# Two weight units side by side at the start of a stage, direct high halves, and SSM outputs one unit later

**Profile.** One profiled execution on the slowest core, in us unless ns is written; L12 is line 12 of the kernel. 1 busy time (PEld: TensorE's weight loads), 2 busy tenths in 40 slices (PEclk: granted clock), 3 DMA queues, 4 the chain that ended last, 5 costly groups with the idle time before them and its releaser, 6 DMA issues.

```text
span 1521.4 us, 18158 instructions
## 1 busy us (share of the span) xinstructions
PE 1445.2 (95%) x6682; PEld 1121.7 (74%) x6686; DVE 637.5 (42%) x1124; ACT 829.4 (55%) x1157; POOL 203.5 (13%) x235
## 2 busy tenths in 40 slices
PE   3999999999999999999999999899989999999994
PEld 2886776666668878888888886677767888888883
DVE  4883326545634335555235244755333210212124
ACT  5642846566655556666446466654567554535331
POOL 0120110000001111111111111110101111111111
PEclk9999999999999999999999999999999999999997
DMA  7896774544447878888878898654566887888871
GB/s 249 193 175 142 165 167 103 119 106 102 100 113 200 194 175 181 197 199 187 202 176 197 202 213 185 144 130 121 132 145 139 191 205 174 202 188 189 194 150 56
DMA packets 77602, 251.13 MB, mean 165 GB/s; under 512 B 15568, under 2 KB 16720, under 8 KB 77392
## 3 DMA queue, kind: packets, MB, share of 16 engines
q0 software_dynamic: 32544, 118.50, 43.3%
q1 hardware_dynamic: 44544, 128.37, 28.2%
q10 hardware_dynamic: 432, 3.15, 0.6%
HBM read 128.09 MB, written 3.41 MB: 86 GB/s over the span
## 4 chain that ended last, share of the span: by engine, by line
PE 88%; DVE 5%; ACT 3%; DMA 2%; issue 1%; SPq 1%; POOLq 0%; POOL 0%; DVEq 0%; ACTq 0%
PE pg L471 25%; PE pg L473 25%; PE pg L472 25%; PE ps L616 1%; PE py L679 1%; DMA toep<-k_dram 1%; PE px L633 1%; PE py L635 1%; DVE x_lo L1266 1%; PE ps L751 1%; PE ps L582 1%; PE ps L577 1%; PE ps L761 1%; PE ps L626 1%; DMA w_lo<-w_raw 1%
## 5 line engine op out<-in xcount | busy, mean ns | idle before, releaser
L471 PE MATMUL pg<-x_hi,w_hi 128*128 128x512 f32 x1184 | 474.7, 401 | 12.3 <-DVE x_lo L1266 11.6
L472 PE MATMUL pg<-x_lo,w_hi 128*128 128x512 f32 x1184 | 463.4, 391 | 0.0
L473 PE MATMUL pg<-x_hi,w_lo 128*128 128x512 f32 x1184 | 463.3, 391 | 0.0
L439 POOL DMA_DIRECT2D w_lo<-w_raw x226 | 194.8, 862 | 1277.0 <-ACT w_lo L853 1250.9
L852 ACT ACTIVATE w_hi<-w_raw 128x1024 fp32r<-128x1024 f32 x226 | 237.5, 1051 | 134.7 <-PE pg L473 113.1
L471 PEld LDWEIGHTS pg<-x_hi,w_hi 128*128 128x128 f32 x1184 | 223.8, 189 | 69.1 <-issue 12.3
L472 PEld LDWEIGHTS pg<-x_lo,w_hi 128*128 128x128 f32 x1184 | 223.9, 189 | 47.4 <-issue 3.0
L473 PEld LDWEIGHTS pg<-x_hi,w_lo 128*128 128x128 f32 x1184 | 223.7, 189 | 47.4
L853 ACT ACTIVATE w_lo<-w_raw 128x1024 fp32r<-128x1024 f32 x226 | 236.4, 1046 | 0.0
L473 PE MATMUL pg<-act_hi,w_lo 128*128 128x512 f32 x432 | 170.2, 394 | 0.0
L472 PE MATMUL pg<-act_lo,w_hi 128*128 128x512 f32 x432 | 170.2, 394 | 0.0
(11 more groups left out here) (260 smaller groups left out, 1493.8 us busy)
## 6 DMA issues: line engine op xcount, KB each, us to landing
w_raw<-weights SPq DMA_DIRECT2D x226, 512.0 KB, 4.7
w_lo<-w_raw POOLq DMA_DIRECT2D x226, 512.0 KB, 5.7
hid<-x SPq DMA_DIRECT2D x4, 512.0 KB, 5.6
hid<-x ACTq DMA_DIRECT2D x1, 2048.0 KB, 11.6
out<-hid SPq DMA_DIRECT2D x8, 256.0 KB, 2.0
u_dram<-hid SPq DMA_DIRECT2D x4, 256.0 KB, 7.4
pairs<-u_dram SPq DMA_DIRECT2D x8, 128.0 KB, 9.2
cst<-consts SPq DMA_DIRECT2D x1, 514.0 KB, 7.8
```

The costliest lines, as they stand in the source:

```text
L439: pool.dma_start(w_lo[:, s], w_raw[:, s], accum_op=ALU.add).then_inc(lo_in[s], 16)
L471: pe.matmul(bank[:], wh, xh(k), start=n == 0, stop=False)
L472: pe.matmul(bank[:], wh, xl(k), start=False, stop=False)
L473: last = pe.matmul(bank[:], wl, xh(k), start=False, stop=n == len(ks) - 1)
```

**Old kernel.**

| what | before |
|---|---|
| time, median of 3 runs | 1523.81 us (1522.82 to 1524.82) |
| time of the profiled execution | 1523.17 us |
| its span | 1521.4 us |
| mean granted TensorE clock | 0.985 |
| TensorE busy | 1445.2 us (95%) |
| ScalarE busy | 829.4 us (55%) |
| VectorE busy | 637.5 us (42%) |
| share of the chain of waits: TensorE, VectorE, ScalarE, DMA | 88%, 5%, 3%, 2% |
| TensorE waiting for `x_lo` in the products of line 471 | 11.6 us in 8 waits, the longest 5.5 |
| TensorE waiting for the `toep` transfer | 1.4 us, once |

**Computes.**

```python
# first block
xn = rmsnorm(h, norm1_gain)
q, k, v, u, gates = split(xn @ w_in)
o = diff_attention(rope(rmsnorm(q)), rope(rmsnorm(k)), v, lam)
y = s5_layer(u)                      # state space: chunk inputs, scan, chunk outputs
g = gelu(y); s = g * sigmoid(g @ w_glu + b_glu)
h = h + (sigmoid(gates_a) * (o @ w_attn_proj) + sigmoid(gates_s) * (s @ w_ssm_proj)) @ w_out
up = causal_dwconv(rmsnorm(h, norm2_gain) @ w_up)
h = h + (silu(gate) * val) @ w_down
# second block
m = hybrid_mixer(rms_norm(h, mix_norm_pre))
h = h + rms_norm(m, mix_norm_post)
a = relu(rms_norm(h, mlp_norm_pre) @ w_ff_in)
h = h + rms_norm((a * a) @ w_ff_out, mlp_norm_post)
```

**Change tried.**

- `side_by_side` runs two units with k outermost, into both `pg` banks. It takes units u0 and u1 at the start, and ff0 and ff1 where the second MLP begins; there the statistic of each k goes ahead of its six products.
- The high halves for norm2, norm3 and norm4 are made by ScalarE straight from `hid` times the gain; the low halves by one VectorE instruction from `hid`, the gain and the high half, with no `nrm` tile between.
- The SSM outputs go behind the last of the first gates in place of the last but one. Their turns go behind k of head 0, and q of head 0 stands ahead of glu; v of head 0 moves between glu and ssm. GELU and the high halves of g follow ScalarE's k eviction and the weight split of q.

```diff
-    u += [("k", 0), ("glu", 0), ("glu", 1), ("q", 0)] + [("ssm", n) for n in range(4)] + [("v", 0)]
+    u += [("k", 0), ("q", 0), ("glu", 0), ("glu", 1), ("v", 0)] + [("ssm", n) for n in range(4)]
...
+            def side_by_side(names, xh, xl, first_split, ahead_of=None):
+
+                for name in names:
+                    u, o = UNIT[name], TILE[name]
+                    pe.wait_ge(lo_in[u % RING], 16 * (u // RING + 1))
+                    if o >= 2:
+                        pe.wait_ge(pg_free[o % 2], o // 2)
+                for k in range(KT):
+                    if ahead_of is not None:
+                        ahead_of(k)
+                    pe.wait_ge(xlo_done, first_split + k + 1)
+                    for name in names:
+                        s, bank = UNIT[name] % RING, pg[TILE[name] % 2]
+                        wh, wl = w_hi[:, s, k, :], w_lo[:, s, k, :]
+                        pe.matmul(bank[:], wh, xh(k), start=k == 0, stop=False)
+                        pe.matmul(bank[:], wh, xl(k), start=False, stop=False)
+                        last = pe.matmul(bank[:], wl, xh(k), start=False, stop=k == KT - 1)
+                        if k == KT - 1:
+                            last.then_inc(tile_done, 1)
...
-                      10: [lambda: chunk_outputs(0), lambda: chunk_outputs(1)],
-                      11: [lambda: output_turns(0), lambda: output_turns(1)]}
-            for t in range(SSM_T):
-                named(("u", t), XH, XL, first_split=SPLIT["norm1"] if t == 0 else None)
-                if t == 0:
-                    input_turns()
+                      11: [lambda: chunk_outputs(0), lambda: chunk_outputs(1)]}
+            side_by_side([("u", 0), ("u", 1)], XH, XL, SPLIT["norm1"])
+            input_turns()
+            for t in range(2, SSM_T):
+                named(("u", t), XH, XL)
...
             named(("k", 0), XH, XL)
+            output_turns(0)
+            output_turns(1)
+            named(("q", 0), XH, XL)
             for m in range(SSM_T):
                 glu(m)
-            named(("q", 0), XH, XL)
+            named(("v", 0), XH, XL)
             kq_sums(0, "k", 0)
             for n in range(4):
                 ssm(n)
-            named(("v", 0), XH, XL)
             kq_sums(0, "q", 1)
...
+                        if a == 0 and stat_n == 6:
+                            side_by_side([(ups[0], 0), (ups[0], 1)], XH, XL, SPLIT[split_in], stat5)
+                            a = 2
...
-                split_hi("norm2", m, x_hi[:, m], nrm[:, m % 2])
+                put(act.activation(x_hi[:, m], hid[:, m], ACT.Copy, scale=par("norm2", m)), xhi_done)
...
-                if k >= 2:
-                    act.wait_ge(xlo_done, SPLIT["norm4"] + k - 1)
-                put(act.activation(nrm[:, k % 2], hid[:, k], ACT.Copy, scale=par("mlp_pre", k)), gained)
+                put(act.activation(x_hi[:, k], hid[:, k], ACT.Copy, scale=par("mlp_pre", k)), xhi_done)
                 square(5, k, hid[:, k])
-                act.wait_ge(gained, k + 1)
-                put(act.activation(x_hi[:, k], nrm[:, k % 2], ACT.Copy), xhi_done)
...
-            def scaled(group, m, gain, last=KT - 1):
-
-
-                put(ts(nrm[:, m % 2], hid[:, m], par(gain, m), ALU.mult), src_done)
-                for k in ([m - 1] if m > 0 else []) + ([m] if m == last else []):
-                    split_lo(SPLIT[group] + k, x_lo[:, k], nrm[:, k % 2], x_hi[:, k])
+            def gained_lo(group, k, gain):
+
+                dve.wait_ge(xhi_done, SPLIT[group] + k + 1)
+                put(stt(x_lo[:, k], hid[:, k], par(gain, k), x_hi[:, k].bitcast(F32), ALU.mult, ALU.subtract), xlo_done)
```

More of the change, by code:

```diff
@@ L124 @@
 _o = 0
-for _n, _w in (("norm1", 8), ("s", 4), ("mix", 8), ("norm2", 8), ("act", FF1), ("norm3", 8), ("rec", 4),
-               ("act2", FF2)):
+for _n, _w in (("norm1", 8), ("s", 4), ("mix", 8), ("act", FF1), ("rec", 4), ("act2", FF2)):
     SRC[_n] = _o
@@ L323, in build @@
         sq_done, sq_read, rstd_ready = sem("sq_done"), sem("sq_read"), sem("rstd_ready")
-        sq5_read, gained = sem("sq5_read"), sem("gained")
+        sq5_read = sem("sq5_read")
         lane_act, lane_dve, lam_dve = sem("lane_act"), sem("lane_dve"), sem("lam_dve")
@@ L722, in ffn @@
                                 first = i == 0 and n == 0
-                                named((up, i), XH, XL, first_split=SPLIT[split_in] if first else None,
-                                      ahead_of=stat5 if first and stat_n == 6 else None)
+                                named((up, i), XH, XL, first_split=SPLIT[split_in] if first else None)
                     else:
@@ L952, in _ @@
                     act.activation(rstd[:], px[:], ACT.Copy).then_inc(px_free, 1)
-                if n == 10:
+                if n == 11:
                     for half in range(2):
@@ L962, in _ @@
                             ins.then_inc(ps_free[SUSE[use] % 2], 1)
[L963 to L974, removed]
             act.dma_start(rtab[:], rope).then_inc(r_landed, 16)
@@ L1025, in _ @@
             kq_out(0, "k", 0, "kg")
+            ahead(("q", 0))
+            for half in range(2):
+                use = ("yt", half)
+                bank = ps_ready(act, use)
+                for t in range(2):
+                    ins = act.activation(y5[:, 2 * half + t].rearrange("p (c s) -> p s c", s=STEP),
+                                         bank[:, t].rearrange("p (s c) -> p s c", c=NCH), ACT.Gelu_apprx_tanh)
+                ins.then_inc(ps_free[SUSE[use] % 2], 1)
+            ps_read(act, ("yt", 0))
+            ps_read(act, ("yt", 1))
+            for t in range(SSM_T):
+                put(act.activation(g_hi[:, t], y5[:, t], ACT.Copy), xhi_done)
+            kq_out(0, "q", 1, "qg")
             for m in range(SSM_T):
@@ L1028, in _ @@
             ln_and_exp()
-            ahead(("q", 0))
+            ahead(("v", 0))
             for m in range(SSM_T):
                 split_hi("s", m, s_hi[:, m], y5[:, m])
-            kq_out(0, "q", 1, "qg")
+            free(act.activation(v_raw[:], done(("v", 0)), ACT.Copy), ("v", 0))
             head_root(("ssq_k", 0), 0, C_EPS, 1.0 / 64, rs_k)
@@ L1035, in _ @@
                 ahead(("ssm", n))
-            ahead(("v", 0))
-            free(act.activation(v_raw[:], done(("v", 0)), ACT.Copy), ("v", 0))
             head_root(("ssq_q", 0), 1, C_EPS64, 1.0, rs_q)
@@ L1130, in _ @@
                             square(3, m, hid[:, m])
-                            split_hi("norm3", m, x_hi[:, m], nrm[:, m % 2])
+                            put(act.activation(x_hi[:, m], hid[:, m], ACT.Copy, scale=par("mix_pre", m)), xhi_done)
             act.dma_start(lru_b[:], lru_w).then_inc(l_landed, 16)
@@ L1613, in _ @@
                 add_squares(2, m - 1)
-                scaled("norm2", m, "norm2")
+                if m > 0:
+                    gained_lo("norm2", m - 1, "norm2")
+            gained_lo("norm2", KT - 1, "norm2")
             root_ready(2)
@@ L1653, in _ @@
                             add_squares(3, m - 1)
-                            scaled("norm3", m, "mix_pre")
+                            if m > 0:
+                                gained_lo("norm3", m - 1, "mix_pre")
+            gained_lo("norm3", KT - 1, "mix_pre")
             root_ready(3)
@@ L1755, in _ @@
                 if m > 0:
-                    split_lo(SPLIT["norm4"] + m - 1, x_lo[:, m - 1], nrm[:, (m - 1) % 2], x_hi[:, m - 1])
-            split_lo(SPLIT["norm4"] + KT - 1, x_lo[:, KT - 1], nrm[:, (KT - 1) % 2], x_hi[:, KT - 1])
+                    gained_lo("norm4", m - 1, "mlp_pre")
+            gained_lo("norm4", KT - 1, "mlp_pre")
             order = ffn_order(FF2)
```

**Predicted.** TensorE was taken to set the end, busy for 95% of the span with 88% of the chain of waits. 1523.8 + 2 (start) + 4 (SSM) - 0.5 (residual splits) = 1529.3 us, range 1522.5 to 1534.

**Effect.** Change in run time: +0.46%.

The changed kernel takes 1530.36 us in the median (1528.38 to 1532.29, six executions), the kernel before 1523.32 us (1521.71 to 1524.82, six executions). The ratio is 1.0046 with a 95% interval of 1.0034 to 1.0058: 7.0 us slower. The profiled execution of the changed kernel took 1532.29 us, with a span of 1530.4 us, so it lies at the upper end of its range; it is 9.0 us longer than the profiled one of before.

A forecast was written before the change was run, and what follows sets the result against it.

The forecast's parts named there:

- The bank wait: SSM stretch: the gate now ahead of the outputs needs a bank ScalarE frees late, so starts 3.5 us later than they did.
- The clock behind that wait: SSM stretch, at the gate moved before the outputs: it starts from a longer idle; no size given.
- the SSM part: SSM stretch up to glu: the gate's later start, new waiting at glu and older bank waits gone, together +4 us.
- GELU: At glu: later GELU makes TensorE wait some 2.5 us more, while about 1 us of older bank waits goes.
- The start: First u units: the pair waits for the second unit's low weights, and ScalarE's work moves with it; about +2 us.
- The residual splits: Second MLP: the pair ends 2 us earlier, but root, weight split and eviction hold its successor; 0 to -1 us.
- The forecast's case for a faster kernel: Weights land by 26 us, clock rises sooner, second MLP's pair keeps 2 us, gate's bank free: 1520.5 us; faster 0.10.
- the main term: SSM stretch, forecast +4 us together: one more gate runs before the outputs and must wait for its bank.

**Why the prediction was right, and where its terms were off.**

**The main cause.** The SSM outputs, work that needs none of the two accumulation banks, used to stand where ScalarE was blocked. Moved one unit later, they left the last gate standing there, which does need a bank: the one that ScalarE frees behind the split of a weight unit that lands at 127 us. TensorE idled for 5.08 us in place of 1.44 us, and then ran the gate in 8.5 us at a granted clock of 0.64 in place of 5.6 us at 1.00. These two make 6.5 us of the 9.0 us by which the two profiled executions differ; the medians differ by 7.0 us. With the outputs alone put back the kernel took 1523.65 us; with the eviction put ahead of the weight split, and the outputs left late, it took 1524.23 us; as changed it took 1530.36 us.

**The bank wait (forecast 3.5 us later, measured 3.6).** The forecast read that the eviction at 128.42 stood behind the weight split, and that a gate in that place would begin after it. It began at 129.60, where the outputs had begun at 125.55. The Trainium skill, "Perfetto Trace Analysis", section "Tensor Engine Instruction (MATMUL, LD_WEIGHTS)", says that "ACT/DVE/GPSIMD are strict FIFO"; the trace agrees with it for ScalarE: the finished gate waited 10.0 us longer for its eviction than when the eviction was put first (128.88 against 118.86 us).

**The clock behind that wait (left out of the sum).** The forecast said that the gate starts "from a longer idle" but gave it no microseconds. It measured 2.9 us (8.5 us of gate in place of 5.6), and 2.9 and 2.3 us in two other kernels in which this gate waited some 5.1 us (the kernel before with the SSM move alone, and the changed kernel with GELU ahead of the weight split). This is why the SSM part, forecast as +4 us, shows as +8.3 us up to the first value product in the two profiled executions (8.7 less the 0.4 of the start), with 1.3 us more of slow clock in the outputs behind. The latter isn't firm: the same outputs took 22.4 us before, 20.8 us with the eviction first and 23.7 us in the changed kernel.

**GELU (forecast 2.5 us of new waiting, less 1 us of old).** Measured: 2.24 us of new waiting for the low half of g, less 0.66 and 0.86 us of bank waits that the new order ended, so +0.7 us where the forecast had +1.5. The kernel with only the outputs put back has that wait of 2.24 us in it and took 1523.65 us in the median, but four of its ten executions took 1526.67 to 1529.59 us; and in the kernel before with the SSM move alone the wait was followed by some 1.5 us of slow products. That this part costs nothing beyond 0.7 us is not shown.

**An error in adding.** The forecast's terms for the SSM, 3.5 us for the bank, 2.5 us of new waiting and 1 us of old waiting less, add up to 5 us. It wrote 4.

**The start (forecast +2 us, measured +0.4 us).** The step that failed was the landing time of the second unit's low weights. The sum took 8.68 us from a transfer of later in the stretch, so 31 us; it had landed by 28.18 us, when the pair began. The three transfers of this kind that the kernel before issued from 14.1 to 24.2 us landed 5.9 to 7.8 us after their issue, which points to 28.3 to 30.2 us. The pair ended at 41.5 us and not at 43.5, and ScalarE, held by other work and a table load, evicted the first unit at 41.94 us, where it had been at 41.75. The forecast had ScalarE's work move with the pair, and it didn't. The saved waiting of TensorE was worth nothing for the same reason: the transfer that releases the first gate hangs on ScalarE, and it began at 45.68 us in place of 45.49.

**The residual splits (forecast 0 to -1 us, measured -0.4 us in the trace).** The reason was as forecast: the pair ends earlier and its successor waits. The products of the statistic for this MLP began at 1131.81 us before and at 1142.32 after, 10.5 us later; the unit behind the first two began at 1154.59 and at 1164.67, 10.1 us later. The start of that unit in the timeline before, and then TensorE's timeline of the changed kernel, at the end of the second MLP's pair and at the next unit:

```profile
1154.59 0.39 PE L471 MATMUL pg<-x_hi,w_hi 128*128 128x512 f32 x1
```

```profile
1161.76 0.40 PE L491 MATMUL pg<-x_hi,w_lo 128*128 128x512 f32 x1
1164.67 0.47 PE L470 MATMUL pg<-x_hi,w_hi 128*128 128x512 f32 x1 [2.51 <-ACT rel L1247]
```

Before, the first unit of this MLP took up its last k at 1148.34 us, and the second unit ran behind it: 24 products at 0.23 us, 5.5 us, which hid ScalarE's work. Here the next unit can't begin until ScalarE has made the root (1160.80 to 1162.1), split a weight unit (to 1164.0) and evicted the first of the pair. Most of what the pair gained is given back as a wait of 2.51 us. With the SSM move undone, pairs and direct halves together took 1523.29 us, as the kernel before.

**The sum.** It gave 1529.3 us, and 1530.36 us was measured. The mechanism of the main term was right, but that the total came so near is in part luck: the start was 1.6 us too high, the SSM part had no clock in it and was too low, and the slip in adding took off 1 us. The forecast's case for a faster kernel, 1520.5 us, was given without its terms, and three of its conditions were not met: the second unit's weights landed at 28.2 us and not by 26, the gate's bank wasn't free, and of the pair's 2 us 0.4 us were kept.

**What to carry to other kernels.**

Before work that needs no bank is moved, see what it covers: a filler that stands where an in-order engine is blocked may be the only thing TensorE can do there. A matmul unit needs its own operands and also the eviction of the unit two before, and that eviction is as late as the latest thing that stands ahead of it on its engine; put evictions ahead of a prefetch that may wait for a transfer. And price an idle time of TensorE together with the slow products that follow it: 3.6 us more of waiting cost another 2.9 us in the trace here.

**What the runs showed of the hardware that was not expected.**

The clock behind a short gap was not the same in each profiled execution. In the middle of the SSM outputs TensorE waits 2.17 us in all eight kernels. The next group of eight products then took 1.05 us in the changed kernel, in the kernel before with the SSM move alone, and in the changed kernel with two things moved ahead of weight splits on ScalarE (the gate's eviction and GELU). It took 0.98 us in the kernel before, and 0.58 us in the other four: the changed kernel with the eviction moved alone, with GELU moved alone, with the SSM move undone and with the outputs put back. The wait of 2.24 us ahead of glu was followed by products that began each 0.43 us with the SSM move alone, and each 0.23 us in the changed kernel. In the chain of waits of the changed kernel, and of the one with the eviction first:

```profile
149.58 1.08 PE ps L596 x4
150.66 1.05 PE ps L601 x8
```

```profile
141.19 0.62 PE ps L596 x4
141.81 0.58 PE ps L601 x8
```

The stretch of outputs differed by it between 20.8 and 23.7 us. The executions of one kernel differ by 4 to 8 us here. No kernel was profiled twice, so how much of that is this clock is not shown. A single profile is then no measure of a change of 2 us in this kernel, and the medians are.
